# Decay-level products of a chunked recurrence, split into key quarters and key halves that lie in different columns of the matmul array

## The diff under test

At levels of 2, 4 and 8 frames the keys of a chunk are cut into four quarters of 32, at 16 and 32 frames into two halves of 64; each part meets only its own share of the queries (16 or 32 of the 64 columns). Blocks of 2w frames never straddle a part. At 32 frames only the lower 32 keys of each half are taken. The level of 64 frames is as it was. Products go from 8 to 32 a level at 2, 4 and 8 frames, and from 8 to 16 at 16 and 32; waits, increments and masks are unchanged.

```diff
+def level_parts(s):
+
+    w = LEVELS[s - 1]
+    return 1 if w == 64 else 2 if w > 8 else 4
...
                         if s:
                             at = x * HW2 + c * DH
-                            n = level_keys(s)
-                            ins = m.matmul(LV[(s + 1) % 2][0:n, at:at + DH],
-                                           klv[:, x * T + c * P:x * T + c * P + n],
-                                           qlv[:, at:at + DH], start=True, stop=True)
+                            parts = level_parts(s)
+                            for i in range(parts):
+                                k0, n, nq = P // parts * i, level_keys(s) - P // parts * (parts - 1), DH // parts
+                                ins = m.matmul(LV[(s + 1) % 2][k0:k0 + n, at + i * nq:at + (i + 1) * nq],
+                                               klv[:, x * T + c * P + k0:x * T + c * P + k0 + n],
+                                               qlv[:, at + i * nq:at + (i + 1) * nq], start=True, stop=True)
```

## What the kernel has to compute

```python
def hgrn2_recurrence(q, k, log_f, v):
    """S_t = diag(f_t) S_{t-1} + k_t v_t^T, o_t = S_t^T q_t, chunkwise over CHUNK frames."""
    ...
    def step(state, inp):
        qc, kc, gc, vc = inp
        b = jnp.cumsum(gc, axis=2)
        o_inter = jnp.einsum('bhtk,bhkv->bhtv', qc * jnp.exp(b), state)
        diff = b[:, :, :, None, :] - b[:, :, None, :, :]
        decay = jnp.where(causal, jnp.exp(jnp.minimum(diff, 0.0)), 0.0)
        scores = jnp.einsum('bhtk,bhtsk,bhsk->bhts', qc, decay, kc)
        o = o_inter + jnp.einsum('bhts,bhsv->bhtv', scores, vc)
        ...
```

## Where the time went without the edit

| | before |
|---|---|
| time, median of 3 runs | 2084.03 us (2084.02 to 2084.07) |
| the profiled execution's own time | 2084.45 us |
| its span in the trace | 2082.7 us |
| PE busy (matmuls) | 2062.7 us, 99% |
| PEld busy (weight loads) | 1701.1 us, 82% |
| DVE busy | 1059.1 us, 51% |
| ACT busy | 830.9 us, 40% |
| POOL busy | 253.1 us, 12% |
| the level products (line 2988) | 384 records, from 870.7 to 1084.1 us |

### Profiler output for the unedited kernel

How to read it: one execution, slowest core, us unless ns; L and a number is a source line. 1 busy time by engine, 2 the same in 40 slices (tenths; PEclk the granted TensorE clock), 3 DMA queues, 4 the chain that set the end, 5 groups by cost and what they waited for, 6 DMA issues and landing times.

```text
span 2082.7 us, 26554 instructions
## 1 busy us (share of the span) xinstructions
PE 2062.7 (99%) x10534; PEld 1701.1 (82%) x10534; DVE 1059.1 (51%) x1796; ACT 830.9 (40%) x1540; POOL 253.1 (12%) x307
## 2 busy tenths in 40 slices
PE   8999999999999999999999999999999999999998
PEld 7987567888888888888888888888977779888887
DVE  4745767565555354665666333333655555333334
ACT  4345674443333344323335222323445554223232
POOL 7400000100000000223331000000433110000000
PEclk9999999999999999999999999999999999999999
DMA  6336413343332222221213233322332232332222
GB/s 167 99 90 94 56 41 102 86 117 98 85 102 101 101 100 93 72 82 62 81 42 112 81 101 102 101 85 97 122 102 81 71 102 71 101 101 102 90 93 81
DMA packets 167512, 190.85 MB, mean 92 GB/s; under 512 B 18818, under 2 KB 137133, under 8 KB 167389
## 3 DMA queue, kind: packets, MB, share of 16 engines
q1 hardware_dynamic: 163469, 175.25, 26.9%
q0 software_dynamic: 3904, 13.90, 3.6%
q10 hardware_dynamic: 16, 0.00, 0.0%
HBM read 181.79 MB, written 7.34 MB: 91 GB/s over the span
## 4 chain that ended last, share of the span: by engine, by line
PE 96%; DVE 2%; ACT 1%; issue 1%; DMA 0%; POOL 0%; SPq 0%; POOLq 0%; DVEq 0%; ACTq 0%
PE bank L2510 26%; PE bank L2410 13%; PE bank L2411 12%; PE bank L2412 12%; PE bank L2449 2%; PE bank L2450 2%; PE bank L2451 2%; PE bank L2988 2%; PE bank L2679 1%; PE bank L3023 1%; PE bank L3025 1%; PE bank L3024 1%; PE bank L3044 1%; PE bank L3046 1%; PE bank L3045 1%; PE bank L2695 1%
## 5 line engine op out<-in xcount | busy, mean ns | idle before, releaser
L1604 DVE TENSOR_TENSOR WHL<-raw,WHL 128x1024 fp32r<-128x1024 f32 (+1 forms) x309 | 391.9, 1270 | 456.3 <-ACT WHL L973 456.0
L973 ACT ACTIVATE WHL<-raw 128x1024 fp32r<-128x1024 f32 (+1 forms) x309 | 325.4, 1054 | 508.7 <-PE bank L2510 334.3
L2410 PE MATMUL bank<-HXh,WHL 128*128 128x512 f32 x1136 | 447.6, 394 | 0.0
L2412 PE MATMUL bank<-HXh,WHL 128*128 128x512 f32 x1136 | 442.6, 390 | 0.0
L2411 PE MATMUL bank<-HXl,WHL 128*128 128x512 f32 x960 | 373.7, 389 | 0.0
L2510 PE MATMUL bank<-WHL,HXh 128*128 128x512 f32 x1344 | 362.3, 390 | 0.1
L2510 PEld LDWEIGHTS bank<-WHL,HXh 128*128 128x128 f32 x1344 | 251.3, 188 | 52.8 <-issue 1.4
L2410 PEld LDWEIGHTS bank<-HXh,WHL 128*128 128x128 f32 x1136 | 213.3, 188 | 48.1 <-issue 4.0
L2412 PEld LDWEIGHTS bank<-HXh,WHL 128*128 128x128 f32 x1136 | 213.2, 188 | 45.4
L2411 PEld LDWEIGHTS bank<-HXl,WHL 128*128 128x128 f32 x960 | 180.3, 188 | 36.0
L2510 PE MATMUL bank<-WHL,HXl 128*128 128x512 f32 x672 | 208.4, 389 | 0.0
(11 more groups left out here) (336 smaller groups left out, 3205.2 us busy)
## 6 DMA issues: line engine op xcount, KB each, us to landing
raw<-in_mlp_w_up_dram SPq DMA_DIRECT2D x64, 512.0 KB, 4.5
raw<-in_mlp_w_down_dram SPq DMA_DIRECT2D x64, 512.0 KB, 4.3
raw<-in_w_up_dram SPq DMA_DIRECT2D x44, 512.0 KB, 5.1
raw<-in_a_w_in_dram SPq DMA_DIRECT2D x32, 512.0 KB, 4.6
raw<-in_w_in_dram SPq DMA_DIRECT2D x22, 512.0 KB, 4.8
raw<-in_w_down_dram SPq DMA_DIRECT2D x22, 512.0 KB, 4.2
raw<-in_w_kv_dram SPq DMA_DIRECT2D x16, 512.0 KB, 4.2
rel_dram<-GB POOLq DMA_DIRECT2D x1, 5120.0 KB, 54.7
```

Source lines behind the costliest of these rows:

```text
L973: return a.activation(dst, src, ACT.Copy, **k)
L1604: v.tensor_tensor(dst(1), src, dst(0).bitcast(F32), ALU.subtract).then_inc(w_lo, 1)
L2410: m.matmul(b[:, :], w[0][:, k, :], x[0][:, k, :], start=(k == 0), stop=False)
L2412: return m.matmul(b[:, :], w[1][:, k, :], x[0][:, k, :], start=False, stop=(k == KD - 1))
```

## Expected

The prediction took TensorE (PE) to bound the kernel where the change acts. Savings of 6.4 us at 2 to 8 frames and 3.4 at 16 and 32 sum to 9.8 us, giving 2074.5 us, range 2067 to 2084.

## Timing with the edit

Faster: a run takes 0.7% less time than it did.

| | before | after |
|---|---|---|
| time, median | 2084.05 us (2084.02 to 2084.07, 4 runs) | 2069.69 us (2069.37 to 2069.76, 4 runs) |
| span of the profiled execution | 2082.7 us | 2068.0 us |
| ratio, 95% interval | | 0.993 (0.9918 to 0.9942) |
| PE busy | 2062.7 us | 2046.5 us |
| PE and PEld records, each | 10534 | 11238 |

The kernel got 14.4 us (0.7%) shorter, although it issues more matmuls. From the page of the kernel after: the span, the busy times, and the chain that ended last by engine, to set beside the earlier trace rows.

What follows compares the result with a forecast made beforehand.

Steps and rivals of the forecast that it cites:

- PE bounds the stage, and nearly all reaches the end: Level products: PE is 96% of the chain that ended last and hardly waits, so nearly all of 9.8 us reaches the end.
- The load sets a burst's length, 49 ns a record for 32 keys alone: Level products: weight load sets the length, about 23 ns a record per 32 keys; 16 records of 32 keys take 0.78 us.
- the slow side of 2107 us: Split levels: quarters overlap only in streaming, loads stay serial, 3.1 + 0.3 us a burst; about 2107 us; slower given 0.13.
- A burst of quarters takes 1.05 us: Levels of 2 to 8 frames: 64 overlapping records take 1.05 us, against 3.1 one after the other and 0.78 ideal.
- A burst of halves takes 1.15 us with 64 keys and 0.78 with 32: Levels of 16 and 32 frames: 32 records in two halves take 1.15 us (64 keys) and 0.78 (32 keys).
- Entering a narrow burst costs 0.31 us: Entry of a burst of narrow tiles: idle on issue, 0.35 us each, 0.31 net.
- The sum: All split levels: -6.4 us at 2 to 8 frames and -3.4 at 16 and 32, together -9.8 us.

## Review

### Why the prediction was right in its direction, and too small

**The main cause.** The kernel took 2069.69 us instead of 2084.05, 14.4 us less, because matmuls with 32 or 64 stationary columns that lie in different columns of the array overlap in TensorE, in their weight loads and in their streams. With the same matmuls in another order, so that neighbours lie in the same quarter or half, it took 2086.77 us: 17.1 us more and nothing left of the gain. The matmuls of a level of 2, 4 or 8 frames of one head pair (a burst: 64 records now, 16 before) took 1.83 us that way, from the first start to the next dense matmul, and 0.66 us with the quarters in turn; with whole keys they had taken 1.71.

**PE bounds the stage, and nearly all reaches the end: right.** PE held 96% of the chain that ended last before and after. The four head pairs got 3.89, 3.88, 3.90 and 2.74 us shorter in the trace, 14.4 together, the measured difference.

**The load sets a burst's length, 49 ns a record for 32 keys alone: off.** That line came from bursts with 128, 96 and 64 keys, all with 64 streamed columns: 107, 82 and 67 ns a record from start to start. Records of 64 keys with 32 streamed columns, one half after the other, took 56 ns, so in the 67 it was not the load alone that set the time; with 56 in place of 67 the four widths lie 25 to 27 ns apart. Records of 32 keys with 16 streamed columns, one quarter after the other, took 28.6. The forecast that bursts of quarters one after the other would be slower than whole keys held (1.83 against 1.71 us); its size did not (3.1 against 1.89 in busy time was forecast), and with it the slow side of 2107 us was too dark: the slowest order that was run took 2086.77.

**A burst of quarters takes 1.05 us: this term was mis-sized.** It took 0.74 us in the same measure of busy time. What was off was not the overlap but the 49 ns under it. The forecast had rightly seen, from sixteen small float32 records in other columns and rows that took 0.3 us together, that such records overlap. It put the burst at 1.05 instead of 3.1 us, 3.0 times shorter and not 4, because the two records of one product share a quarter. Measured, four quarters of the columns gave 28.6 / 10.3 = 2.8 times, over the same records in one part after the other. Why it is less than 4 no run shows. The Trainium skill, in "TensorE: Matmul & The Clock Gate", section "Part 3: Packing small matmuls — row/col tiling", has 2.38 times for three column tiles of 32 with 512 streamed columns; 2.8 for four lies along with that, though here a product is two records of 16 streamed columns each.

**A burst of halves takes 1.15 us with 64 keys and 0.78 with 32: nearly right, by luck.** They took 1.12 and 0.70. The forecast had too long a record alone (for 64 keys the 67 ns of 64 streamed columns instead of the 56 of 32, for 32 keys 49 instead of 32) and too good an overlap (2 times; 1.78 / 1.05 = 1.7 and 1.03 / 0.63 = 1.6 were measured). The two errors nearly cancelled.

**Entering a narrow burst costs 0.31 us: the wrong measure.** The idle time of the load engine before it is real, 0.35 us each time a burst of 32 or 64 stationary columns follows a dense matmul, and never at the exit. But it isn't the loss. Loads run ahead of their matmuls; the load of a dense matmul leads by 0.2 us, and the idle time mostly eats that lead. In matmul starts the entry grew from 0.22 or 0.23 to 0.32 us, so it cost 0.1, and the overlap of the burst's tail with the next dense matmul shrank by another 0.1. The Trainium skill, "TensorEngine Tiling (Array Packing)", section "Tiling Modes", says that a change of the tiling mode drains TensorE; the trace agrees at the entry, where the load waits until the streamed matmul ahead is nearly through, and shows no idle time of the load engine at the way back to 128 columns.

**The sum.** Quarters: 0.53 us saved a burst was forecast; 0.95 was measured, from dense matmul to dense matmul, 12 times: 11.4 instead of 6.4 us. Of the 0.42 us between them 0.31 are the burst's length and 0.11 the entry and exit. Halves: 0.43 and 0.41 forecast, 0.56 and 0.58 measured, 4 times each: 4.6 instead of 3.4. Together 16.0, of which 14.4 arrived. The forecast had 9.8 us, two thirds of the 14.4.

**What was not foreseen.** In the last head pair TensorE came to wait: 1.88 us in three waits where there had been 0.42. With the last pair's levels put back to whole keys, that pair took 32.53 us in the trace against 29.75, and the kernel 2072.70 us. Part of this limit was very likely there before and hidden: around the level of 16 frames TensorE waits for GpSimd's keys and then for VectorE's operand of the next dense matmul, and from the level's first record to that matmul it took 2.01 us before and 2.00 after, 0.79 and 0.78 us after VectorE began that operand. These waits were read from the traces; no run took them away. The other three pairs show no such waits; there 5.3 us or more of other work stands between two levels.

**Where the streams come in.** The forecast spoke of the load alone. With every part streamed against all 64 queries instead of its 16 or 32, the kernel took 2075.24 us, and with halves instead of quarters 2074.08. So 5.5 us of the gain need each part to meet only its own queries, and 4.4 need quarters and not halves; the two overlap and don't add up.

### What to carry to other kernels

A product whose useful results lie in diagonal blocks can be split along its stationary columns into 32- or 64-wide parts, each at its own partitions of PSUM and against its own share of the stream; here the gain came only when parts of different columns followed one another directly (2069.69 us, against 2086.77 with the parts one after the other), so the part belongs in the innermost loop. A time per record that is carried over to a narrower one should come from records in which the same thing sets the pace: load and stream have to be told apart first. Price it by start-to-start distances of neighbours in the timeline (dense matmul before to dense matmul behind), not by busy time and not by the load engine's idle time, which mostly hides in the loads' lead. And look at what stands between two bursts: where there was little, in the last head pair, part of the gain turned into waits for the engines that make the next operands.

### What the runs showed of the hardware that wasn't expected

- Start to start, a float32 record with 128 contraction rows took, by stationary width, streamed columns and order:

| stationary columns | streamed | parts in turn | one part after the other |
|---|---|---|---|
| 32 in four quarters | 16 | 10.3 ns | 28.6 ns |
| 32 in four quarters | 64 | 16 ns | |
| 32 in two halves | 32 | 20 ns | 32 ns |
| 32 in two halves | 64 | 32 ns | |
| 64 in two halves | 32 | 33 ns | 56 ns |
| 64 in two halves | 64 | 34 ns | |
| 64 in one half | 64 | | 67 ns |
| 96 | 64 | | 81 to 83 ns |
| 128 | 64 | | 107 ns |

- The time of a record alone went with the stationary columns where few columns were streamed for them: 28.6 ns (32 with 16 streamed), 56 (64 with 32), 82 (96 with 64) and 107 (128 with 64). With 64 streamed columns and 32 or 64 stationary ones it was 64 to 68 ns divided by the number of parts in turn, whichever the width.
- The Trainium skill, "TensorEngine Tiling (Array Packing)", section "Instruction Overhead", says that a matmul with one streamed column has the same latency as one with 60. The float32 records of the runs, taken in turn in four quarters, did not come at one price: 16 streamed columns took 10.3 ns a record from start to start and 64 took 16, the records lasted 185 and 220 ns in the profile, and the kernel took 2069.69 against 2075.24 us.
